# First layer's attention turned round: values stationary, probabilities divided before their turn, band heads normed later and scored in pairs

**Profile.** One profiled execution on the slowest core, in us unless ns is written; L12 is line 12 of the kernel. 1 busy time (PEld: TensorE's weight loads), 2 busy tenths in 40 slices (PEclk: granted clock), 3 DMA queues, 4 the chain that ended last, 5 costly groups with the idle time before them and its releaser, 6 DMA issues.

```text
span 1462.8 us, 17984 instructions
## 1 busy us (share of the span) xinstructions
PE 1420.9 (97%) x6692; PEld 1173.0 (80%) x6692; DVE 1164.8 (80%) x1035; ACT 955.5 (65%) x827; POOL 8.4 (1%) x49
## 2 busy tenths in 40 slices
PE   7899999999988999999999999999999999999998
PEld 6778788887867888888888888888888888888886
DVE  6974554546786899899888899889888988888987
ACT  5473544335574777777777777767777776777774
POOL 2000000000000000000000000000000000000000
PEclk9999999999999999999999999999999999999999
DMA  8403755365513799999999999989999999999993
GB/s 277 157 30 137 257 182 189 114 223 173 185 47 101 253 386 367 355 378 375 331 358 371 375 346 375 379 306 368 373 368 359 368 366 322 374 376 354 369 375 129
DMA packets 181600, 421.53 MB, mean 288 GB/s; under 512 B 9240, under 2 KB 12364, under 8 KB 181516
## 3 DMA queue, kind: packets, MB, share of 16 engines
q1 hardware_dynamic: 178460, 418.56, 79.9%
q0 software_dynamic: 560, 1.59, 0.4%
q10 hardware_dynamic: 2496, 0.23, 0.1%
HBM read 419.28 MB, written 1.06 MB: 287 GB/s over the span
## 4 chain that ended last, share of the span: by engine, by line
PE 85%; DVE 8%; ACT 3%; issue 2%; DMA 1%; ACTq 0%; DVEq 0%
PE ps L1681 26%; PE ps L1683 26%; PE ps L1682 25%; DVE w_lo L1028 2%; PE ps L2054 2%; DVE w_lo L1439 1%; PE ps L1781 1%; DVE h L1568 1%; PE ps L2020 1%; PE ps L1775 1%; ACT w_hi L641 1%; PE ps L1774 1%; PE ps L1796 1%; ACT w_hi L879 1%; PE ps L2032 0%
## 5 line engine op out<-in xcount | busy, mean ns | idle before, releaser
L1439 DVE TENSOR_TENSOR w_lo<-raw,w_hi 128x2048 fp32r<-128x2048 f32 x336 | 768.6, 2291 | 105.8 <-ACT w_hi L879 105.0
L879 ACT ACTIVATE w_hi<-raw 128x2048 fp32r<-128x2048 f32 x336 | 644.7, 1919 | 243.0 <-PE ps L1683 242.9
L1681 PE MATMUL ps<-w_hi,xT_hi 128*128 128x512 f32 (+2 forms) x1312 | 514.8, 392 | 13.4 <-issue 4.8
L1683 PE MATMUL ps<-w_hi,xT_lo 128*128 128x512 f32 (+2 forms) x1312 | 507.7, 387 | 0.0
L1682 PE MATMUL ps<-w_lo,xT_hi 128*128 128x512 f32 (+2 forms) x1312 | 506.9, 386 | 0.0
L1681 PEld LDWEIGHTS ps<-w_hi,xT_hi 128*128 128x128 f32 x1312 | 246.9, 188 | 66.2 <-issue 10.0
L1683 PEld LDWEIGHTS ps<-w_hi,xT_lo 128*128 128x128 f32 x1312 | 246.8, 188 | 50.8
L1682 PEld LDWEIGHTS ps<-w_lo,xT_hi 128*128 128x128 f32 x1312 | 247.1, 188 | 47.2
L1681 PE MATMUL ps<-w_hi,hT_hi 128*128 128x512 f32 (+1 forms) x548 | 215.4, 393 | 2.4 <-DVE hT_lo L1042 2.4
L1028 DVE TENSOR_TENSOR w_lo<-raw,w_hi 128x2048 fp32r<-128x2048 f32 (+4 forms) x65 | 138.3, 2138 | 97.8 <-ACT w_hi L641 97.7
L1683 PE MATMUL ps<-w_hi,hT_lo 128*128 128x512 f32 (+1 forms) x548 | 213.6, 390 | 0.0
(11 more groups left out here) (264 smaller groups left out, 691.2 us busy)
## 6 DMA issues: line engine op xcount, KB each, us to landing
raw<-in_od_ex_gate_dram SPq DMA_DIRECT2D x112, 1024.0 KB, 6.0
raw<-in_od_ex_up_dram SPq DMA_DIRECT2D x112, 1024.0 KB, 6.2
raw<-in_od_ex_down_dram SPq DMA_DIRECT2D x112, 1024.0 KB, 6.1
raw<-in_od_w_qkv_dram SPq DMA_DIRECT2D x12, 1024.0 KB, 5.1
raw<-in_ev_ff_gate_dram SPq DMA_DIRECT2D x10, 1024.0 KB, 5.3
raw<-in_ev_ff_up_dram SPq DMA_DIRECT2D x10, 1024.0 KB, 6.0
raw<-in_ev_ff_down_dram SPq DMA_DIRECT2D x10, 1024.0 KB, 4.9
raw<-in_ev_w_in_dram SPq DMA_DIRECT2D x5, 1024.0 KB, 9.0
```

The lines of the kernel that those rows point to most:

```text
L879: act.activation(w_hi[:, (DENSE + q) % SPLIT, :], raw[:, r, :], ACT.Copy).then_inc(hi_ready, 1)
L1439: dve.tensor_tensor(w_lo[:, k, :], raw[:, raw_of(DENSE + q), :], w_hi[:, k, :].bitcast(F32), ALU.subtract).then_inc(lo_ready, 1)
L1681: pe.matmul(out, x_hi, hi, start=start, stop=False)
L1683: return pe.matmul(out, x_lo, hi, start=False, stop=stop)
```

**Timings so far.**

| what | value |
| --- | --- |
| time, median of 3 | 1467.06 us |
| the profiled execution's own time | 1464.9 us |
| its span | 1462.8 us |
| PE busy | 1420.9 us (97%) |
| DVE busy | 1164.8 us (80%) |
| ACT busy | 955.5 us (65%) |
| mean DMA rate | 288 GB/s |
| PE share of the chain that ended last | 85% |

**Reference program.**

```python
# layer 0, mixer: u = rmsnorm(h) @ w_in; columns: c_q 256, c_kv 128, k_rope 32, band q/k/v 3 x 512
# latent heads (8): q (256 x 96), k (256 x 96), v (256 x 64), each head's q and k normed, rotary part turned
# band heads (8):   q, k, v (256 x 64), q and k normed, learned relative bias on the scores
for i in range(2):                                  # two blocks of 128 queries
    q0, k_end = i * 128, (i + 1) * 128
    s = q[:, :, q0:k_end] @ k[:, :, :k_end].T * scale   # (+ bias for band heads)
    p = softmax(where(k_chunk <= q_chunk, s, -inf))     # chunks of 64 frames
    outs.append(p @ v[:, :, :k_end])
y = concat(latent heads, band heads)                # 256 x 1024
h = h + y @ w_out
h = h + (silu(rmsnorm(h) @ w_gate) * (rmsnorm(h) @ w_up)) @ w_down
# layer 1: differential attention in the same style, then top-2-of-8 experts
```

**Modification.**

- Values are the stationary operand and turned probabilities move, two heads into the two halves of 128 PSUM partitions, so the head outputs come out already turned (features by queries). The second turn of the outputs, its copies and the group division are gone from layer 0; ScalarE and VectorE make the high and low part from the values' PSUM bank directly.
- The probabilities are divided by their row sums by VectorE, ahead of their turn (`normalize`). All copies of turned probabilities are ScalarE's, into four buffers where there were two.
- The loop goes by pairs of heads. Band scores of a pair alternate between its two 64-row halves. Fillers run twice a pair, and only for 6 of the 10 steps.
- Norming of the band q and k, and their turn, move behind the first heads' scores. The bias is scaled by ScalarE and masked by a memset of GpSimd.
- The first two chunks of the out projection are put around the last two pairs' values.

Layer 1 keeps its own form; its functions only lose their `layer` argument.

```diff
         s0 = carve(work, 11072, S0, 384)
         qta, kta = carve(tail, 0, A_HEADS, T), carve(tail, 2048, A_HEADS, T)
         qtb, ktb = carve(tail, 4096, B_HEADS // 2, T), carve(tail, 5120, B_HEADS // 2, T)
-        pt0 = carve(work, 7488, 2, 384)
+        pt0 = carve(work, 7488, 4, 384)
         bias_rev = carve(tail, 0, B_HEADS, T)
         rel = carve(work, 5440, 384)[0:B_HEADS, :]
         sq_c = carve(work, 11072, TT, O_BQ)
...
             return x[:, 0:TT * C_HEADS].rearrange("p (t g) -> p t g", t=TT)[:, :, half * C_HEADS // 2:(half + 1) * C_HEADS // 2]
         def score_bank(unit):
-            return SCORE_BANKS[unit % len(SCORE_BANKS)]
-        def output_bank(layer, n):
-            per, width = (2, 2 * C_DH) if layer else (4, A_V)
-            return 4 + n // per % 2, [t * per * width + n % per * width for t in range(TT)]
+            return SCORE_BANKS[unit // 16][unit % 16]
+        def score_before(unit):
+            found = [v for v in range(unit // 16 * 16, unit) if score_bank(v) == score_bank(unit)]
+            return found[-1] if found else None
+        def output_bank(n):
+            return 4 + n // 2 % 2, [t * 4 * C_DH + n % 2 * 2 * C_DH for t in range(TT)]
+        def turned_outputs(u):
+            return ps[:, TURNED_BANK[u], :].rearrange("p (a b) -> p a b", b=T)
         GATHER_BANK = (2, 0, 2, 0)
...
                     act.activation(u[:, 0, a:a + m], ps[:, 4 + 2 * (j % 2), 0:m], ACT.Copy,
                                    scale=rstd[:, 4 * layer:4 * layer + 1]).then_inc(proj_act[layer], 1)
-            def turn_q(f, dst, rows, col):
+            def scale_bias():
+                act.wait_ge(bias_landed, 16 * B_HEADS)
+                last = bias_rev[:, 0, T - 1:T]
+                keys_first = bass.AP(last.tensor, last.offset, [[last.ap[0][0], P], [T, B_HEADS], [-1, T]])
+                act.activation(bias[:, :, :], keys_first, ACT.Copy, scale=B_DH ** 0.5).then_inc(bias_scaled, 1)
+            def turn_q(f, dst, rows, col, bank=None):
                 act.wait_ge(qk_psum, f + 1)
-                act.activation(dst, blocks(f % 4)[0:rows], ACT.Copy, scale=gcol[0:rows, col:col + 1]).then_inc(q_turned, 1)
+                act.activation(dst, blocks(f % 4 if bank is None else bank)[0:rows], ACT.Copy, scale=gcol[0:rows, col:col + 1]).then_inc(q_turned, 1)
             def exponentials(u, unit, s, slot):
...
                 act.activation(s[:, slot, P:384], s[:, slot, P:384], ACT.Exp, scale=-1.0,
                                bias=negmax[:, u, 1:2], accum_out=psum_l[:, u, 1:2]).then_inc(exp_done, 1)
-            def turn_p(head, pt):
+            def turn_p(head, pt, slots):
                 act.wait_ge(p_psum, head + 1)
-                if head >= 2:
-                    act.wait_ge(pv_done, head - 1)
-                act.activation(pt[:, head % 2, :], ps[:, 2 + head % 2, 0:384], ACT.Copy).then_inc(p_turned, 1)
-            def turn_y(layer, half):
+                if head >= slots:
+                    act.wait_ge(pv_done, head - slots + 1)
+                act.activation(pt[:, head % slots, :], ps[:, 2 + head % 2, 0:384], ACT.Copy).then_inc(p_turned, 1)
+            def heads_hi(u):
+                act.wait_ge(pv_done, 4 * u + 4)
+                act.activation(xT_hi[:, 2 * u:2 * u + 2, :], turned_outputs(u), ACT.Copy).then_inc(yT_hi, 1)
...
             act.wait_ge(a_sums, 1)
             act.activation(rs[:, 0:32], ss[:, 0:32], ACT.Sqrt, scale=1.0 / A_NOPE, bias=eps[:, 0:1])
             act.activation(rs[:, 32:48], ss[:, 32:48], ACT.Sqrt, scale=1.0 / A_ROPE, bias=eps[:, 0:1]).then_inc(a_roots, 1)
+            scale_bias()
             project("in", 0, u0, EVEN_IN, [UP_AFTER])
             act.wait_ge(proj_vec[0], UP_AFTER + 1)
...
             for t in range(TT):
                 for half in range(2):
                     turn_q(4 * t + 2 * half, qta[0:A_QK, 4 * half:4 * half + 4, t * P:(t + 1) * P], A_QK, G_AQ)
-            for t in range(TT):
-                turn_q(8 + 2 * t, qtb[:, :, t * P:(t + 1) * P], P, G_BQ)
             act.wait_ge(lam_sums, 1)
             act.activation(lams[:, 2:4], lams[:, 0:2], ACT.Exp).then_inc(lam_exps, 1)
             out0 = AT["out0", 0, 0]
...
                     split_to(out0 + i // 3)
                 if i < A_HEADS + B_HEADS:
                     exponentials(i, i, s0, i % S0)
-                if i >= A_HEADS + TURN_LAG:
-                    turn_p(i - TURN_LAG, pt0)
-            turn_y(0, 0)
-            turn_y(0, 1)
+                if i in (2, 3):
+                    t = i - 2
+                    turn_q(8 + 2 * t, qtb[:, :, t * P:(t + 1) * P], P, G_BQ, 4)
+                if i >= TURN_LAG:
+                    turn_p(i - TURN_LAG, pt0, 4)
+                if i in (8, 12, 16):
+                    heads_hi(i // 4 - 2)
+            heads_hi(3)
             split_to(WIDE_FROM + SPLIT - 1)
...
                 dve.tensor_tensor(x1, tmp[0], tmp[1], ALU.subtract)
                 link(dve.tensor_tensor(x2, tmp[2], tmp[3], ALU.add))
-            def turn_k(f, dst, rows, col):
+            def turn_k(f, dst, rows, col, bank=None):
                 dve.wait_ge(qk_psum, f + 1)
-                dve.tensor_scalar(dst, blocks(f % 4)[0:rows], gcol[0:rows, col:col + 1], None, ALU.mult).then_inc(k_turned, 1)
+                dve.tensor_scalar(dst, blocks(f % 4 if bank is None else bank)[0:rows], gcol[0:rows, col:col + 1], None, ALU.mult).then_inc(k_turned, 1)
             def scores(u, unit, s, slot, factor, added, slot_head):
...
                     dve.wait_ge(p_psum, slot_head + 1)
                 for t, (a, n) in enumerate(((0, P), (P, T))):
-                    ins = dve.tensor_tensor_reduce(out=s[:, slot, a:a + n], in0=ps[:, score_bank(unit % 16), a:a + n], in1=added[t],
+                    ins = dve.tensor_tensor_reduce(out=s[:, slot, a:a + n], in0=ps[:, score_bank(unit), a:a + n], in1=added[t],
                                                    scale=-factor, scalar=3e38, op0=ALU.add, op1=ALU.min, accum_out=negmax[:, u, t:t + 1])
                 ins.then_inc(max_ready, 1)
-            def turn_p(head, pt):
-                dve.wait_ge(p_psum, head + 1)
-                if head >= 2:
-                    dve.wait_ge(pv_done, head - 1)
-                dve.tensor_copy(pt[:, head % 2, :], ps[:, 2 + head % 2, 0:384]).then_inc(p_turned_mla, 1)
-            def low_y(layer, half):
+            def normalize(head):
+                dve.wait_ge(exp_done, head + 1)
+                link(dve.reciprocal(rinv[:, head, :], psum_l[:, head, :]))
+                for t, (a, n) in enumerate(((0, P), (P, T))):
+                    p = s0[:, head % S0, a:a + n]
+                    ins = dve.tensor_scalar(p, p, rinv[:, head, t:t + 1], None, ALU.mult)
+                ins.then_inc(p_normed, 1)
+            def heads_lo(u):
+                dve.wait_ge(yT_hi, u + 1)
+                dve.tensor_tensor(xT_lo[:, 2 * u:2 * u + 2, :], turned_outputs(u), xT_hi[:, 2 * u:2 * u + 2, :].bitcast(F32),
+                                  ALU.subtract).then_inc(yT_ready, 1)
...
             dve.tensor_copy(gcol[:, 0:DC], ps[:, 7, 0:DC]).then_inc(mix_ready, 1)
...
             dve.wait_ge(rows_landed, 16 * n_rows)
...
             for t in range(TT):
                 low_part(4 + t, cT(hT_lo, t), cT(hT_hi, t), 3).then_inc(c_ready, 1)
             project("in", 0, u0, EVEN_IN, range(1, UP_AFTER))
-            dve.wait_ge(bias_landed, 16 * B_HEADS)
-            for head in range(B_HEADS):
-                dve.scalar_tensor_tensor(out=bias[:, head, :], in0=reversed_keys(head, 0, T), scalar=B_DH ** 0.5, in1=mask[:, P:384],
-                                         op0=ALU.mult, op1=ALU.add)
             dve.wait_ge(unit_used, AT["ukv", 0, 0] + 1)
+            dve.wait_ge(rel_stored, 16)
             for t in range(TT):
                 for m in range(2):
                     dve.tensor_copy(kva[:, t, m * N:(m + 1) * N], ps[:, 4 + 2 * t + m, :]).then_inc(up_vec, 1)
...
             dve.tensor_reduce(ss[:, 48:80].rearrange("p (t g) -> p t g", t=TT),
                               sq_b.rearrange("p t (g d) -> p t g d", d=B_DH), AX.X, ALU.add).then_inc(u_sums, 1)
             turn_mla_keys(0)
-            dve.wait_ge(u_roots, 2)
-            link(dve.reciprocal(rs[:, 48:80], rs[:, 48:80]))
-            for t in range(TT):
-                heads = u0[:, t, O_BQ:O_BV].rearrange("p (g d) -> p g d", d=B_DH)
-                ins = dve.tensor_tensor(heads, heads, rs[:, 48 + 16 * t:64 + 16 * t].unsqueeze(2).to_broadcast([P, 16, B_DH]), ALU.mult)
-            ins.then_inc(qk_normed, 1)
             turn_mla_keys(1)
             project("in", 0, u0, EVEN_IN, range(UP_AFTER + 1, IN_J))
-            for t in range(TT):
-                turn_k(8 + 2 * t + 1, ktb[:, :, t * P:(t + 1) * P], P, G_BK)
-            def head_outputs(layer, g):
-                per, width, step = (2, 2 * C_DH, 2) if layer else (4, A_V, 1)
+            def normalize_band():
+                dve.wait_ge(u_roots, 2)
```

(217 more changed lines are left out.)

25 lines of the change are left out of this document (12 added, 13 removed).

**Forecast.** TensorE bounds the old loop, VectorE (37 us) and ScalarE (36 us) the new one. From 75.5 us, last values near 115, out projection as if begun near 110 rather than 120.2: 10 us gained, 1457 us, range 1452 to 1463.

**After the run.** New time over old: 0.9977, so close to no change.

The kernel after takes 1464.01 us (median of 20 runs), the kernel before beside it 1467.48 us. The ratio is 0.9977, with a 95% interval of 0.997 to 0.9985: faster by 2.2 to 4.4 us, where 10 us were forecast. 1464.0 us is just outside the forecast range of 1452 to 1463.

What follows compares the result with a forecast made beforehand.

Steps and rivals of the forecast that it cites:

- TensorE bounds the loop before, one head every 2.41 us, and its work shrinks to about 33 us.: Head loop: TensorE runs densely from 79.17 to 117.7 us; with fewer fillers it alone would need about 33 us.
- The first scores start 4 us earlier because the band norms leave the chain.: Ahead of the loop: band norms and two band turns leave VectorE's chain, so scores may start near 75 us.
- VectorE and ScalarE become the bound at 37 and 36 us, so the last values are done near 115 us.: Head loop: from 75.5 us both engines finish near 113 us, and the last values near 115 us.
- The open point: Head loop: some of the 10 us gain is open to engines waiting for each other; no size given.
- All copies on ScalarE.: Head loop: ScalarE's turned copies at 0.486 us for all 16 heads, making 28 us with the exponentials.
- The strongest way to the other side: Head loop: engines wait at over 3 us a head, TensorE's clock falls, 1471 us; chance of slower 0.05.
- All later work is TensorE-bound, so the gain stays.: Behind the loop: TensorE bounds everything that follows, so the 10 us gain lasts to the end.

**Why the prediction had the sign right and the size wrong.**

The kernel got faster by 3.4 us where 10 were forecast. The main cause of the shortfall is the new division of the probabilities: it is issued on VectorE behind the row maxima of scores made in the same step, and TensorE's turn of those probabilities waits for it. Times below are counted in each trace from the start of the turn of the latent queries to the second weight unit of the dense block, the changed stretch. It took 80.68 us before and 78.68 after. With the divisions left out alone it took 73.67 us: 5.0 us of the 8.0 by which the kernel missed the forecast (78.68 against 80.68 - 10 = 70.7). These 5.0 us hold the division's work, its place in the order and the low clock behind its waits. With only the order changed, the turn one head and the values one pair later, the stretch took 76.68 us, so the place in the order is worth some 2.0 of them; how the rest splits wasn't measured.

- *TensorE bounds the loop before, one head every 2.41 us, and its work shrinks to about 33 us.* Right in kind, and 33 us was more than it needed: PE was busy for only 28 of the 40 us from 75 to 115 us. Two things overlap that weren't counted on to do so: two heads' values in the two column halves take 0.80 us a pair (1.28 forecast, 1.22 before), and a band pair's scores from the two row halves 0.91 us (1.68 before). The 2.41 us hold for the band heads alone, the others took 1.1 to 2.2 us; the sum started from the loop's whole 38.5 us, so this did no harm.
- *The first scores start 4 us earlier because the band norms leave the chain.* They start 3.5 us earlier, of which the norms account for 1.6, but the gain didn't last. The norms only moved to where VectorE must make them ahead of the first division, and TensorE waits for that 3.3 us; with the band turns and a split behind it, head 6 comes 4.1 us later than before. With the norms put back ahead of the loop alone, the kernel took 1464.05 us, the same as the kernel after.
- *VectorE and ScalarE become the bound at 37 and 36 us, so the last values are done near 115 us.* This is the step that failed, in its form and not only in size. The loads were overstated: ScalarE was counted at 1.26 us a head for exponentials by adding the accumulator reads, but those rows overlap the next one, and heads follow every 0.90 us (75.72 to 76.62 us in the trace); from 75 to 115 us VectorE was busy for 31.4 us and ScalarE for 27.9. By the forecast's own rule the loop should then have been shorter than forecast. It was longer: the last values ended at 123.0 us of the span, where 115 was forecast, and each engine was idle for a fifth to a third of the time from 75 to 115 us. The loop's pace is limited by a ring through TensorE and VectorE, whose waits the forecast put at nothing: scores, row maximum, division, turn, values, next scores, 4.07 us a pair. Weight splits lengthen the steps in which they fall: the last ten heads' scores took 4.74 us a pair in the mean, against 4.69 before, and all that the kernel gained behind head 6 (6.6 us) lies behind the last scores, where the output division and the second turn are gone. With the three splits made ahead of the loop, the stretch from the first turn of probabilities to the first chunk of the out projection got 2.9 us shorter for 6.9 us less VectorE work in it, and the ring stayed at 4.06 us.
- *The open point, "lock-step waits between the three engines".* It was named as a deduction from the 10 us and given no size, though the diff shows where they come from: the turn at step i takes head 2i-2, whose division is issued behind the maxima of head 2i. With the turn one head later and the values one pair later the kernel took 1461.69 us with all its work, 2.2 us less by the ratios to the kernel before; the intervals of the two ratios overlap, and the 2.0 us of the trace are the firmer sign.
- *All copies on ScalarE.* Counted as load only. With the division out, the copies close the next ring (3.85 us a pair) with ScalarE busy for 30.2 of 40 us, and giving the latent heads' copies back to VectorE saved another 1.45 us. Division and copies account for 6.5 of the missing 8.0 us; the rest, about 1.5 us, was not taken apart.
- *The clock.* The strongest way to the other side held a fall of TensorE's clock. It did fall, to a mean of 0.66 from 80 to 85 us (between its levels of 1.2 and 2.4 GHz) after 3.3 us of waiting and to 0.74 from 105 to 110, and cost about 1 us: with 20 more fillers the clock stayed at 1.00 from 90 us on, the changed stretch took 0.75 us less, and the kernel 1463.24 us, the same as the kernel after within the intervals.
- *All later work is TensorE-bound, so the gain stays.* The gain stayed: at the second weight unit of the dense block the trace after is 3.5 us ahead of the one before (147.62 against 151.16 us of the span), and at the last instruction of VectorE 3.7 us (it starts at 1454.41 us, before at 1458.15). The reason given isn't quite right, as from 460 to 480 us, in the second layer, TensorE was busy for only 17.0 of 20 us before and 16.6 after, both at a clock of 0.83, and in the kernel with 20 more fillers a lead of 2.6 us over the trace before at 430 us was 0.1 us at 475. The spans differ by only 1.8 us (1462.8 and 1461.0), because what is left behind that last instruction, the end of the output's transfer among it, took 3.9 us before and 5.8 after. In the other kernels with divisions it took 4.1 to 5.3 us, so it varies between traces, and nothing shows that the change lengthens it.

One thing stays open. The times give 3.4 us (2.2 to 4.4). The lead of 3.5 us in the traces is 2.0 us from the changed stretch and 1.5 us from ahead of it, where the kernel after and the one with the norms put back began to turn the latent queries at 68.94 us with the full clock from 40 to 50 us. The other five changed kernels began at 70.3 to 70.9 us, like the kernel before (70.48); four of them showed 0.83 from 40 to 50 us, and the one with the later turn 0.74 from 25 to 30 us. So a changed kernel can have either start, and the 1.5 us may be luck; whether the change makes the early start likelier wasn't tried.

The Trainium skill, TensorEngine Tiling (Array Packing), Tiling Modes (Key Properties), says that different tiles of the array can load weights and multiply in parallel. The 0.91 and 0.80 us a pair agree with it. The same page, Performance Considerations (PSUM Bottleneck), warns that after a fourfold speedup of TensorE the copies out of PSUM may become the bottleneck. No run here has such a speedup. With the divisions left out the copies did hold TensorE up, for 8.4 us in all, but with ScalarE busy for only 30.2 of 40 us, so that their place in its queue counts beside their load.

**What to carry to other kernels.**

When a loop goes through three engines, add up two things: each engine's load in a step, and the ring of dependences that closes within a step. The step can't be shorter than the longer of the two, and other work put into one of the ring's queues makes it longer still. An operation added on an engine that has room isn't free if its result is wanted in the step in which it is issued behind that step's new work. Moving work from ahead of a loop into its first steps gains only if nothing there waits for the same engine, so follow the first few items to the point where the loop runs evenly before the earlier start is counted.

**What the runs showed of the hardware.**

- Pairs of matmuls on half of the array overlap in float32 too. Two heads' values with 64 columns of stationary data each, written to PSUM partitions 0 to 63 and 64 to 127, took 0.58 + 0.22 us for what is two times a 256-column and a 128-column matmul. The scores of one latent head, one matmul of each of these lengths, took 0.43 + 0.22 us. The scores of a pair of band heads from the two 64-row halves took 0.91 us, against 1.68 us one after the other before.
- The rows of accumulator reads overlap the instruction behind them: on ScalarE rows of 0.40, 0.19, 0.49 and 0.19 us fit into 0.90 us. So the busy time of such an engine isn't the sum of its rows.
- Undivided outputs of the first layer made the kernel 126 us longer (1592.3 against 1466.4 us), with 378 splits of expert weights in its trace where the kernel after has 336: the time of such a kernel tells nothing of its first layer.
